# A hybrid transformer block on one NeuronCore: SSD gating moved into the first RWKV inverse, FFN weight splits two quarters wide

### What is the reference?

```python
def _ssd_mixer(p, ...):                       # p: [1, 256, 1544]
    z, xbc, dt = jnp.split(p, ...)
    xbc = silu(causal_dwconv(xbc, conv_w, conv_b))
    ...
    y = _ssd_chunked(xh, dt, A, Bm, Cm) + d_skip[:, None] * xh     # needs exp(segsum(a)) per head
    y = y.reshape(b, T, 512) * silu(z)                            # the gating
    y = y.reshape(b, T, 2, 256)
    y = y * rsqrt(mean(y * y, -1, keepdims=True) + eps)           # norm per group
    return y.reshape(b, T, 512) * norm_g

def step(S, inp):                             # RWKV-7, 256 steps; the kernel does it in 2 chunks of 128
    r, w, k, v, a, b = inp
    S = S * w + (S @ a) b^T + v k^T
    return S, S @ r

u = causal_dwconv(hn @ ffn_w_up, conv_w, conv_b)                  # [1, 256, 5632]
f = (silu(gate) * val) @ ffn_w_down
```

### What does the change do?

It rewrites the written orders, and in some places who does a step:

- `dve_rwkv_scaled` is cut into unit keys, AT, BT, KT and RT; the last three stand inside `dve_ssd` now.
- The exponents and the clamp go from VectorE to ScalarE, as Relu of the negated difference, followed by Exp with scale -1.
- The first chunk's gating (`dve_ssd_gate`) is called between the levels of the first RWKV inverse; squares, norm sums, root and rates follow it there. `mem_low(0)` stands at the end of `dve_ssd`, behind the eviction of the last z tiles and the memory's low halves.
- The memory key product and the norm sums change their banks; the bonus sums wait for other steps.
- `base_products(1)` is issued at the end of the first chunk; the second y half goes out through VectorE.
- In the FFN the split works on two quarters per instruction (`split_high_pair`, `split_low_pair`); ScalarE does Silu in odd turns; the hidden low halves are one VectorE instruction for a pair of tiles.

```diff
+        def split_high_pair(act, n, q):
+            chunk = SPLIT[n]
+            if q == 0:
+                act.wait_ge(*at("chunk", CHUNK_NO[chunk]))
+                if split_before(n) is not None:
+                    act.wait_ge(*at("split used", split_before(n)))
+            nc.scalar.activation(pair_of(halves_of(chunk)[0], chunk, q), pair_of(slot(*chunk), chunk, q), ACT.Copy,
+                                 scale=W_SCALE).then_inc(*mark("weights_high", "high", n, q))
+            same(("high", n, q + 1), ("high", n, q))
...
@@ dve_ssd
+            dve_rwkv_bt(dve)
+            dve.wait_ge(*at("ssd cumulative"))
+            nc.vector.tensor_copy(cstok.rearrange("p c h -> p (c h)"), banks[4][:, 32:48]).then_inc(
+                *mark("ssd_vector", "ssd cumulative column"))
             dve_z(dve, 0)
...
-                if g == 0:
-                    dve.wait_ge(*at("ssd silu", 5))
-                exponents(0, g)
-            dve_mem_low16(dve, (0,))
+            dve_rwkv_kt(dve)
+            dve_mem_low16(dve, (0, 1, 2, 3))
...
-            for g in range(2):
-                if g:
-                    dve_mem_low16(dve, (1,))
-                dve.wait_ge(*at("ssd sums", 1, g))
-                dve.wait_ge(*at("ssd cexp", g))
-                dve.wait_ge(*at("ssd mt", 0, g))
-                exponents(1, g)
+            dve_rwkv_rt(dve)
...
-            mem_low(dve, 0)
-            dve_mem_low16(dve, (2, 3, 4))
+            dve_mem_low16(dve, (4,))
             dve_z(dve, 1)
             dve_mem_low16(dve, (5, 6, 7))
-            dve.wait_ge(*at("proj1 out", 12))
-            for g in range(2):
...
+            mem_low(dve, 0)
+
+        def dve_ssd_gate(dve, g):
...
+        def act_ssd_exponents(act, c, g):
+            act.wait_ge(*at("ssd sums", c, g))
+            act.wait_ge(*at("ssd cumulative column"))
+            for i in range(4):
+                hd = 4 * g + i
+                nc.scalar.activation(EX[g][:, i, :], quarters((1, 2, 3, 7)[2 * c + g])[:, i, :], ACT.Relu,
+                                     bias=cstok[:, c, hd:hd + 1], scale=-1.0).then_inc(
+                    *mark("ssd_act", "ssd exponent", c, g, i))
+            act.wait_ge(*at("ssd exponent", c, g, 3))
+            nc.scalar.activation(EX[g], EX[g], ACT.Exp, scale=-1.0).then_inc(*mark("ssd_act", "ssd decays", c, g))
...
@@ pe_rwkv_chunk
             products(c, 0, BT, AT_, "LT bank")
-            base_products(c)
             if c == 0:
-                pe_ssd_norm(pe)
-                pe_mem_rates(pe)
-            else:
-                fill(0)
+                base_products(c)
+            fill(0)
...
                 if c == 0 and n == 0:
+                    pe_mem_rates(pe)
+                if c == 0 and n == 2:
                     pe_ssd_rates(pe)
-                    fill(0)
                 fill(1 + 2 * n)
...
                 fill(2 + 2 * n)
+                if c == 0 and n == 1:
+                    pe_ssd_norm(pe)
...
+            if c == 0:
+                base_products(1)
             fill(15)
@@ dve_rwkv_chunk
+                if c and n == 0:
+                    mem_low(dve, 5)
+                if c == 0 and n == 0:
+                    dve_ssd_gate(dve, 0)
...
                 if c == 0 and n == 0:
+                    dve_ssd_gate(dve, 1)
+                if c == 0 and n == 1:
+                    dve_ssd_rates(dve)
+                if c == 0 and n == 2:
                     dve_ssd_end(dve)
...
-            dve_mem_keys(dve, 2 * c + 1)
-            mem_low(dve, 4 * c + 5)
+            if c:
+                dve_mem_keys(dve, 3)
+            dve.wait_ge(*at("y bank", c, 1))
+            nc.vector.tensor_copy(Y[64:128, :, c * C:(c + 1) * C], quarters(3)[64:128]).then_inc(
+                *mark("solve_vector", "y out", c, 1))
+            if c == 0:
+                dve_mem_keys(dve, 1)
...
@@ pe_bonus_sums
-            pe.wait_ge(*at("mix1", 3))
+            pe.wait_ge(*at(*(("ssd gated", 0) if i else ("mem", "rstd"))))
@@ dve_ffn
-                split_low(dve, n, q[:1])
+                if b:
+                    split_low_pair(dve, *split_turn(SPLIT_1, b))
+                if b % 2 == 0 and b:
+                    dve_hidden_low(dve, b // 2 - 1)
...
-                split_low(dve, n, q[1:])
...
+        def dve_hidden_low(dve, p):
+            dve.wait_ge(*at("hid high", 2 * p + 1))
+            nc.vector.tensor_tensor(hid[:, 2 * p:2 * p + 2, 1, :], hidf[p % 2], hid[:, 2 * p:2 * p + 2, 0, :],
+                                    ALU.subtract).then_inc(*mark("hidden_low", "hid", 2 * p + 1))
@@ act_ffn
-                split_high(act, n, q[:1])
+                if b % 2:
+                    split_high_pair(act, *split_turn(SPLIT_1, b))
                 act.wait_ge(*at("up scaled", b))
...
-                split_high(act, n, q[1:])
+                if b % 2 == 0:
+                    continue
...
+                split_high_pair(act, *split_turn(SPLIT_1, b + 1))
...
@@ the engines' lists
-            pool_hidden(pool)
...
             act_ssd(act)
+            act_bonus(act)
+            mem_high(act, 1)
             act_mem_rates(act)
-            mem_high(act, 1)
+            act_ssd_squares(act)
...
-            dve_rwkv_scaled(dve)
+            dve_kk_unit(dve)
             dve_ssd_taps(dve, 2)
             dve_ssd_raw(dve, 3)
+            dve_rwkv_at(dve)
             dve_ssd_taps(dve, 3)
             dve_ssd(dve)
```

More of the change, by code:

```diff
@@ L533, in split_high, with pair_of, split_low_pair @@
                                      scale=W_SCALE).then_inc(*mark("weights_high", "high", n, q))
+        def pair_of(v, chunk, q):
+            return v[:, q:q + 2, :] if chunk[1] == "rows" else v[:, :, q * P:(q + 2) * P]
+        def split_high_pair(act, n, q):
[7 more added lines that the diff above has]
+            same(("high", n, q + 1), ("high", n, q))
+        def split_low_pair(dve, n, q):
+            chunk = SPLIT[n]
+            dve.wait_ge(*at("high", n, q))
+            nc.vector.scalar_tensor_tensor(pair_of(halves_of(chunk)[1], chunk, q), pair_of(slot(*chunk), chunk, q),
+                                           W_SCALE, pair_of(halves_of(chunk)[0], chunk, q), ALU.mult,
+                                           ALU.subtract).then_inc(*mark("weights_low", "low", n, q))
+            same(("low", n, q + 1), ("low", n, q))
+            if q + 2 == rows_of(chunk):
+                chunk_used(*chunk, ("low", n, q))
         def split_low(dve, n, qs):
@@ L1205, in dve_ssd @@
                     *mark("ssd_vector", "ssd x token-major", c))
[L1206 to L1209, removed]
+            dve_rwkv_bt(dve)
+            dve.wait_ge(*at("ssd cumulative"))
+            nc.vector.tensor_copy(cstok.rearrange("p c h -> p (c h)"), banks[4][:, 32:48]).then_inc(
+                *mark("ssd_vector", "ssd cumulative column"))
             dve_z(dve, 0)
             dve.wait_ge(*at("ssd bc"))
[L1212 to L1220, removed]
+            nc.vector.tensor_tensor(GT, quarters(5), over(const("incl"), 4), ALU.mult).then_inc(
+                *mark("ssd_vector", "ssd gt"))
             for g in range(2):
                 dve.wait_ge(*at("ssd sums", 0, g))
-                dve.wait_ge(*so_far("ssd_vector"))
+                dve.wait_ge(*at("ssd cumulative column"))
                 nc.vector.tensor_tensor(dect[:, 4 * g:4 * g + 4], quarters(1 + g)[:, :, C - 1],
@@ L1295, in act_ssd @@
             for g in range(2):
-                act.wait_ge(*at("ssd exponent", 1, g, 3))
-                nc.scalar.activation(EX[g], EX[g], ACT.Exp).then_inc(*mark("ssd_act", "ssd decays", 1, g))
+                act.wait_ge(*at("ssd mt", 0, g))
+                act_ssd_exponents(act, 1, g)
             act_rwkv_turn(act)
@@ L1328, in pe_ssd_rates @@
             pe.wait_ge(*at("ssd group rates"))
-            pe.wait_ge(*at("k token-major"))
             for n in range(4):
-                mm = nc.tensor.transpose(quarters(5)[:, n, :], group_rate[:, n:n + 1].broadcast_to([P, P]), ident)
+                mm = nc.tensor.transpose(quarters(6)[:, n, :], group_rate[:, n:n + 1].broadcast_to([P, P]), ident)
             mm.then_inc(*mark("ssd_pe", "ssd rates bank"))
@@ L2011, in act_rwkv_chunk @@
                                      ACT.Copy).then_inc(*mark("solve_act", "U", c, g))
-            for g in range(2):
-                lo = 64 * g
-                act.wait_ge(*at("y bank", c, g))
-                nc.scalar.activation(Y[lo:lo + 64, :, c * C:(c + 1) * C], quarters(3 * g)[lo:lo + 64],
-                                     ACT.Copy).then_inc(*mark("solve_act", "y out", c, g))
+            act.wait_ge(*at("y bank", c, 0))
+            nc.scalar.activation(Y[0:64, :, c * C:(c + 1) * C], quarters(0)[0:64], ACT.Copy).then_inc(
+                *mark("solve_act", "y out", c, 0))
             mem_high(act, 4 * c + 5)
```

117 lines of the change are left out of this document (61 added, 56 removed).

### What did one profiled run look like?

One profiled execution on the slowest core, in us unless ns is written; L12 is line 12 of the kernel. 1 busy time (PEld: TensorE's weight loads), 2 busy tenths in 40 slices (PEclk: granted clock), 3 DMA queues, 4 the chain that ended last, 5 costly groups with the idle time before them and its releaser, 6 DMA issues.

```text
span 763.7 us, 16837 instructions
## 1 busy us (share of the span) xinstructions
PE 741.5 (97%) x7250; PEld 603.2 (79%) x7250; DVE 559.7 (73%) x906; ACT 423.1 (55%) x673; POOL 61.7 (8%) x104
## 2 busy tenths in 40 slices
PE   9999889889999999999999999999999999999997
PEld 7888777779868888888886777788878888865554
DVE  4799977663978999998666986899766576663443
ACT  6699452222664666667555763297554566653442
POOL 0000123030021011101002000002002000000000
PEclk9999989999999999999999999999999999999999
DMA  9990252111393456545791563338336065555101
GB/s 320 397 369 22 90 213 99 40 61 56 118 323 111 154 180 219 220 169 201 244 389 46 191 247 116 111 112 329 113 111 221 1 221 222 221 220 180 70 1 55
DMA packets 67145, 129.47 MB, mean 170 GB/s; under 512 B 3968, under 2 KB 28032, under 8 KB 66816
## 3 DMA queue, kind: packets, MB, share of 16 engines
q1 hardware_dynamic: 66032, 126.07, 45.4%
q0 software_dynamic: 320, 1.64, 0.6%
q10 hardware_dynamic: 720, 0.70, 0.3%
HBM read 127.35 MB, written 1.05 MB: 168 GB/s over the span
## 4 chain that ended last, share of the span: by engine, by line
PE 65%; DVE 20%; ACT 9%; DMA 3%; issue 2%; SPq 0%; DVEq 0%
PE bank L590 19%; PE bank L706 14%; PE bank L2971 11%; DVE arena L541 8%; DVE arena L2274 3%; PE bank L2361 3%; PE bank L1437 3%; DMA ring<-in_w_in_dram 3%; PE bank L809 2%; PE bank L700 2%; ACT arena L532 2%; PE bank L1456 1%; PE bank L2842 1%; PE bank L2823 1%; PE bank L1694 1%
## 5 line engine op out<-in xcount | busy, mean ns | idle before, releaser
L541 DVE SCALAR_TENSOR_TENSOR arena<-ring,arena 128x1024 f16<-128x1024 f32 x194 | 228.3, 1221 | 71.1 <-ACT arena L532 70.8
L590 PE MATMUL bank<-hg,arena 128*128 128x256 f16 x2496 | 276.1, 273 | 0.9 <-DVE arena L541 0.9
L590 PEld LDWEIGHTS bank<-hg,arena 128*128 128x128 f16 x2496 | 243.0, 98 | 33.3 <-issue 3.1
L532 ACT ACTIVATE arena<-ring 128x1024 f16<-128x1024 f32 x194 | 191.9, 1043 | 88.1 <-PE bank L2971 37.6
L2971 PE MATMUL bank<-arena 128*128 128x512 f16 (+1 forms) x480 | 83.6, 336 | 0.0
L2971 PEld LDWEIGHTS bank<-arena 128*128 128x128 f16 x480 | 47.0, 98 | 36.1
L706 PE MATMUL bank<-arena 128*128 128x256 f16 x528 | 58.2, 273 | 0.2 <-DVE arena L541 0.2
L706 PEld LDWEIGHTS bank<-arena 128*128 128x128 f16 x528 | 51.5, 98 | 6.8 <-issue 0.9
L706 PE MATMUL bank<-mix,arena 128*128 128x256 f16 x480 | 52.9, 273 | 0.0
L706 PEld LDWEIGHTS bank<-mix,arena 128*128 128x128 f16 x480 | 47.0, 98 | 5.7
L590 PE MATMUL bank<-xv,arena 128*128 128x256 f16 x336 | 37.4, 273 | 0.0
(11 more groups left out here) (404 smaller groups left out, 943.1 us busy)
## 6 DMA issues: line engine op xcount, KB each, us to landing
ring<-in_w_in_dram SPq DMA_DIRECT2D x12, 2048.0 KB, 9.9
ring<-in_ffn_w_up_dram SPq DMA_DIRECT2D x22, 1024.0 KB, 7.5
ring<-in_w_ff_dram SPq DMA_DIRECT2D x8, 2048.0 KB, 8.9
ring<-in_w_ff_dram SPq DMA_DIRECT2D x16, 1024.0 KB, 6.1
ring<-in_ffn_w_down_dram SPq DMA_DIRECT2D x11, 1024.0 KB, 6.1
ring<-in_w_out_dram SPq DMA_DIRECT2D x8, 1024.0 KB, 7.4
ring<-in_w_xk_dram SPq DMA_DIRECT2D x2, 2048.0 KB, 11.6
ring<-in_w_xv_dram SPq DMA_DIRECT2D x2, 2048.0 KB, 8.2
```

What stands on the lines that cost most here:

```text
L532: nc.scalar.activation(quarter(halves_of(chunk)[0], chunk, q), quarter(slot(*chunk), chunk, q), ACT.Copy, scale=W_SCALE).then_inc(*mark("w ...
L541: nc.vector.scalar_tensor_tensor(quarter(halves_of(chunk)[1], chunk, q), quarter(slot(*chunk), chunk, q), W_SCALE, quarter(halves_of(chunk ...
L590: mm = nc.tensor.matmul(out_, weight[a][:, k, cols], src[:, k, b, :], start=(first and i == 0), stop=(last and i == 2), skip_group_check=True)
```

### How long did it take before?

| | |
|---|---|
| median of 3 timed runs | 769.76 us (768.56 to 770.42) |
| the profiled execution | 765.5 us, of which span 763.7 us |
| mean granted TensorE clock | 0.990 |
| TensorE busy | 741.5 us (97%) |
| VectorE busy | 559.7 us (73%) |
| ScalarE busy | 423.1 us (55%) |
| GpSimd busy | 61.7 us (8%) |
| low quarter (VectorE, L541) | 194 of 1.22 us |
| high quarter (ScalarE, L532) | 194 of 1.04 us |

### What was predicted before the run?

TensorE was busy 97% of the span; waits and low clock came to some 13 us. Gains 3.6 + 2.2 + 2.2 = 8.0 us took the median 769.8 to 761.8, range 755.5 to 770.8 (own range 757.5 to 765.5).

### Did it help?

Change in run time: -0.64%.

The changed kernel takes 763.44 us (median of 4 runs, 762.88 to 765.44) against 769.54 for the kernel before beside it: a ratio of 0.9936 [0.9909, 0.9963]. In a later session, where the kernel before had a median of 767.42, it was 0.9939 [0.9919, 0.9959]. The forecast of 761.8 us was 1.6 low, and "faster" came true. The way there was not the forecast's: two of its steps failed in opposite directions.

The account below looks back on a forecast made before the run.

Parts of the forecast that it names:

- Part 1: SSD stage: reordered VectorE work and exponents on ScalarE bring z tile 2 3.3 us and LT 3.5 us earlier.
- 1.1 us of delay: Ahead of the first inverse: GpSimd's bonus product delays VectorE's low halves by 1.1 us, bounds 0 and 2.1.
- The walk's chain on ScalarE: SSD stage: ScalarE's steps from the first decay exponent at 85.5 us put the second decays at 95.0.
- three terms under the lower end of the range: No GpSimd delay (1.1 us), no clock fall (0.6), remaining waits in two inverses closed (about 5): range down to 755.5.
- Part 2: First inverse with gating moved between levels: gains nothing beyond the SSD stage but loses nothing; 3.6 us in all by dX32.
- the 0.6 us for one low-clock stretch about 105 to 109: First inverse: one low-clock stretch costs 0.6 us, since VectorE is the later one there.
- What costs nothing: Moves claimed free: bank and key-order changes, GpSimd's low halves, and w_out's load 4 us earlier with some 70 us to land.
- Third rival: Clock stays at 1.2 GHz through the first inverse, 102 to 121 us, from VectorE waits: 12 us lost, 773.8; chance 0.11.
- Part 3: Between the chunks: TensorE's stop falls from 1.5 to about 0.1 us; 2.2 us gained, 0.7 at low clock.
- Part 4: FFN: TensorE stops waiting for VectorE, pairs take 10.48 us instead of 10.82; 2.2 us gained with 0.2 at first down product.
- second rival: FFN stays bound by VectorE, waiting about 1.2 us for ScalarE's high quarters every odd turn: 770.7 us; chance 0.07.
- The scale: Whole kernel: the median's 4.3 us above the profiled execution carries over, turning 757.5 into 761.8 us.

Follow-up runs that it names:

- wide loads: Changed kernel with two waits on the load queue: w_out issued near 122 us, first FFN weights near 162, beside wide matmuls; 756.23 us, 0.9844.
- the late load: Changed kernel with one more wait on the load queue: w_out issued after the first inverse, about 125 us, instead of at 98.9; 757.12 us, 0.9886.
- either place of the gating: Changed kernel, w_out issued near 122 us and first FFN weights near 162; gatings within the first inverse's levels 756.23 us, ahead of that inverse 758.89 us.
- the load in chunk 2's inverse: Changed kernel with w_out issued only when the first chunk's y products are out, about 142 us; 760.76 us, 0.9905.
- both additions: Changed kernel with eight extra matmuls in the first P product's wait and w_out issued about 124 us instead of at 98.9; 758.88 us, 0.9881.
- the extra matmuls: Changed kernel with eight more 128x256 float16 matmuls between the two groups of the first chunk's first P product; 760.70 us, 0.9923.
- the FFN part alone: Kernel before with only the change's FFN part: two-quarter splits, gate Silu in odd turns, hidden low halves on VectorE; 764.53 us, 0.9966.
- the changed kernel again: Changed kernel run once more with nothing edited and a second profile; 762.87 us, 0.9939 of the kernel before.

### Why was the prediction right, and where it was not?

**Part 1, right.** z tile 2 at 85.59 for 86.25, LT at 98.45 for 99.05: 4.1 us for 3.5. The Relus cost what the scaled copies did, and the collision with GpSimd was there, but had room. ScalarE's and VectorE's timelines:

```profile
85.21 1.14 ACT L1299 ACTIVATE arena<-bank,arena 128x128 f32<-128x128 f32 x4 [2.26 <-DVE arena L1240]
```
```profile
90.73 2.12 DVE L1682 TENSOR_TENSOR arena<-arena 128x1024 f32<-128x1024 f32 x1
...
97.22 1.65 DVE L1404 SCALAR_TENSOR_TENSOR xk<-ring,params,xk 128x256 f16<-128x256 f32 x3
98.79 1.21 DVE L1439 SCALAR_TENSOR_TENSOR sqs<-ring,sqs 128x1024 f16<-128x1024 f32 x1
```

RT takes 2.12 us beside GpSimd's product, for 1.22 alone, but three low halves take 1.65 together, 0.39 more than three alone in the kernel before:

```profile
102.36 1.26 DVE L1380 SCALAR_TENSOR_TENSOR xk<-ring,params,xk 128x256 f16<-128x256 f32 x3
```

I had put 1.1 us of delay there. By the rule of the Trainium skill, page "SBUF — State Buffer", section "Who interferes with whom" (of two such instructions the one issued second waits for the first), what decides is the order of issue. The traces agree, 0.47 or 1.52 us for the same instruction as shown above, and add that the order can differ from one execution to the next. (The walk's chain on ScalarE adds up to 95.2 us, not 95.0, which costs nothing, since 2 us were to spare; and the three terms under the lower end of the range to 6.7 us, so 755.1 and not 755.5.)

**Part 2, wrong on both sides.** I had the first inverse break even: 3.6 us in all by dX32. Without a load beside it, it gains: from LT to the second gate product 25.9 us before, 23.2 with wide loads, and the gating's place alone is worth about 3. With the load it takes 32.0. In the terms of the sum, the 0.6 us for one low-clock stretch about 105 to 109 is what broke: it became some 20 us at 0.50 to 0.62, the sign of being wrong that I had named ("a clock under 1 for over 5 us in the first inverse"), with 2.2 us of pauses. The sentence that failed stands under "What costs nothing": the w_out load "may go out earlier by 4 us [...]; it has some 70 us to land". I asked when the load had to be there, and not what ran beside it. It was issued at 98.9 instead of 103.65, and so ran beside the first levels of the inverse, which pass 128 matmuls in about 4 us. The change lost 5.7 to 7 us to this, by the medians of the late load and of the wide loads.

What the load collides with is TensorE's supply of instructions. Between neighbouring pauses lie 127 or 128 matmuls, that is some 256 instructions with their weight loads. The page has a queue of kind "instruction" with 57 packets and 0.93 MB, and TensorE's 14,500 instructions over 57 are 254 for each packet. The DMA view of a short window shows when a packet starts, here the one ahead of matmul 972, in the changed kernel at 105.0 to 105.5 us and with wide loads at 103.0 to 103.5:

```profile
q8 instruction: 1, 0.02, 11.6%
```
```profile
q8 instruction: 1, 0.02, 14.0%
```

Without a load beside it this packet starts when TensorE has 103 or 108 matmuls left before 972 (wide loads with either place of the gating, the late load, the load in chunk 2's inverse, and both additions); with the load it starts when 5, 2 or none are left. The packet itself takes no longer, 0.9 us in the one and 0.9 to 1.4 in the other. And in all fourteen traces, from 96 to 185 us, each of the 49 pauses that the timeline marks "<- issue" ends 1.2 to 1.6 us after the end of a packet of this queue; so does the stop of 1.8 us with the late load, where the view names a VectorE instruction that had ended 0.85 us before.

Place by place a load makes the pauses longer: 0.90, 1.49 and 2.56 us in the second memory part against none or 0.38; 0.80 to 1.26 in the second dX, just behind the load's end, against none to 0.64; 1.8 to 2.23 at the 32x32 products against none; 2.70 early in the second inverse against none. One pause late in the second inverse reached 2.1 us with no load near: there too the packet started when no matmul was left, and why it came late is open. **Open** as well is how the clock comes into it. In the changed kernel it fell at 104.5 and at 105.5 us in two executions, under the load but before the first pause that shows; with the extra matmuls it fell right behind the pause. The ends of matmuls are modelled, so a slow stretch can hide inside the ten matmuls of 2.25 us at 104.37. Shown is only that with the load away from there the clock stays at 1.00 (wide loads) or falls for 4 us instead of 20 (late load).

**Third rival.** Its place, its clock and its length were right (0.50 to 0.62 from 104 to 124), its trigger was not: the same waits on VectorE stand in the kernel with the late load, at full clock. Its price of 12 us was 5 to 6 too high, against the 5.7 to 7 measured.

**Part 3, right in the stop, its sum not shown.** From the second gate product to w_out 58.9 us before, 57.1 after: 1.9 for 2.2. But this is one pair of executions, and pauses and clock scatter by more than a microsecond here: with the FFN part alone, so in the old order, it is 58.25 us, and in the changed kernel again 58.35. The stop itself is 0.34 in every trace of the new order and 1.5 us in every one of the old, with the base products ahead of it:

```profile
148.17 0.76 PE L1742 MATMUL bank<-arena 64*32 64x32 f32 x64
149.26 1.16 PE L1730 MATMUL bank<-arena 64*128 64x128 f32 x16 [0.34 <-DVE arena L2029]
```

**Part 4, right, a little small.** 2.65 us for 2.2. Ten pairs of turns stand in one row of TensorE's timeline, without an idle stretch: 10.48 us each, as I allowed, where the earlier trace rows had 10.82.

```profile
235.18 104.96 PE L613 MATMUL bank<-hg,arena 128*128 128x256 f16 x960
```

So the 0.34 us for six pairs came as forecast, 2.05 us; the first down product and the rows behind it gave 0.6 where I had 0.2, for a reason that stays open. VectorE's pair takes 10.42 us from scaling to scaling, where my sum was 10.41. Its new steps are those of the sum, 2.21 us from start to start for a wide low half and 0.60 for a hidden one. The second rival did not come: VectorE's 0.91 us of waiting has gone. The stretch of one VectorE pair (all engines), and VectorE's timeline:

```profile
256.33:266.75 10.42, 10.42 (x98) 9.33 (x97) 10.35 (x16) 7.03 (x11) 0.00 (x0) 1.00 0.64 215
```
```profile
246.64 2.29 DVE L551 SCALAR_TENSOR_TENSOR arena<-ring,arena 128x2048 f16<-128x2048 f32 x1
248.85 0.69 DVE L2344 TENSOR_TENSOR arena<-arena 128x512 f16<-128x512 f32 x1
249.45 1.67 DVE L2323 SCALAR_TENSOR_TENSOR arena<-arena,params 128x256 f32<-128x256 f32 x4
```

**The scale, wrong.** I carried the 4.3 us between the profiled execution and the median over to the changed kernel. That offset belonged to the kernel before, and part of it to luck: its profiled execution had LT at 102.59, where the two unlucky ones came 1.3 and 2.2 us later. What the rest of the 4.3 is stays open; in the later sessions, on three chips, the median of the kernel before was 767.4 to 767.6. The changed kernel's profile, 763.05 us, stands 0.4 from its median. On the profiled scale I said 757.5 and it was 763.05, 5.5 too good, by the load; the offset gave 4.3 of it back. The 1.6 us by which the forecast missed are the difference of two errors, and with the load out of the way the sum on the profiled scale (756.0 measured with wide loads, 757.5 forecast) would have been near.

### What carries over to other kernels?

A transfer that moves is part of the change: ask what runs beside it at its new place, not only when its data are due. Stretches of many small matmuls use up instructions fastest, and a load of 400 GB/s belongs beside wide ones (128 of the small ones pass in about 4 us here, 128 of the FFN's in 14); one wait on the queue that issues it was worth as much in the changed kernel as all the rest of the change, and gained nothing in the kernel before. Before carrying an offset from a profiled execution to a median, look for an order in the trace that can fall either way.

### What did the runs show of the hardware?

TensorE pauses at places 127 or 128 matmuls apart where these are short, and the places shift one for one when matmuls are added ahead: none to 2.1 us without a load, and at the same place up to 2.7 longer beside one of 400 to 420 GB/s. Each of these pauses ends 1.2 to 1.6 us after a packet of 16 KB on the instruction queue has ended; beside the load the one ahead of matmul 972 starts when TensorE has 5 matmuls left or fewer, without it when it has over 100. Two executions of the same code can differ by 1 us because one VectorE instruction of 0.47 us comes ahead of or behind GpSimd's. A full-looking TensorE row (3.10 of 4 us) can hide a clock of 0.50.
